# Moving weight conversions of a hybrid encoder layer to other steps of the GpSimd program

## The chip, the cores and the metric

The kernel runs on all 8 cores of one Trainium2 chip. Each core has its own stream of the prompt (4096 positions) and two short sample streams, reads the same weights, and exchanges nothing with the others. The metric is the device time of the slowest core.

## The reference

One layer of a streaming encoder. What matters of it, with the norms and residuals:

```python
D_MODEL, SEQ, BATCH, D_FF, CHUNK, WINDOW = 1024, 4096, 8, 2816, 64, 128

def swiglu(x, w_gate, w_up, w_down):
    return (jax.nn.silu(x @ w_gate) * (x @ w_up)) @ w_down

def layer_forward(x, mixer, norm_g, f1_g, f1_u, f1_d, w_in, ln_g, ln_b,
                  w_ba, w_bg, w_o, f2_g, f2_u, f2_d):
    x = x + 0.5 * rms_norm(swiglu(rms_norm(x, norm_g[0]), f1_g, f1_u, f1_d), norm_g[1])
    h = rms_norm(x, norm_g[2])
    q, k, v, u, gv, ga, gb = jnp.split(h @ w_in, SPLIT_POINTS, axis=-1)
    u = jax.nn.gelu(u, approximate=False)
    vn = layer_norm(jax.nn.gelu(gv, approximate=False), ln_g, ln_b)
    attn, gm, state = mixer(q, k, v, u, vn)
    merged = jax.nn.sigmoid(ga) * (attn @ w_ba) + jax.nn.sigmoid(gb) * (gm @ w_bg)
    x = x + rms_norm(merged @ w_o, norm_g[3])
    x = x + 0.5 * rms_norm(swiglu(rms_norm(x, norm_g[4]), f2_g, f2_u, f2_d), norm_g[5])
    return x, state
```

`mixer` is sliding-window attention with 16 query heads, 2 key heads, a sink for each head and a relative bias, and beside it a gate that mixes positions within chunks of 128. Inputs and weights are float32.

## The kernel before

A core works on tiles of 512 positions, in a list of stages (`STAGES`). Stages 0 to 2 (the first to third) run the first feed-forward on two tiles each, stage 3 (the fourth, `LONE`) on one tile and the sample rows. Then mixers and feed-forwards alternate: stage 4 is the first mixer (`FIRST_M`), stage 5 the down projection of the last first feed-forward, stage 6 (`FIRST_M + 2`) the second mixer, stage 7 the down projection of the first tile's second feed-forward, and so on. A mixer also carries the gate and up projections (`FG`, `FU`) of the feed-forward behind it, as filling between its attention steps.

TensorE computes in bf16, and all weights pass through `ring`, a buffer of six slots (`NSLOT`) of 512 KB. The weights are cut into 99 pieces (`PIECES`): 33 of the first feed-forward, 33 of the mixer, 33 of the second feed-forward (11 of gate, 11 of up, alternating, then 11 of down). The first 33 are converted on their way into the ring. The other 66 are converted once, from the float32 input to the bf16 scratch tensor `wsc` in DRAM. POOL (GpSimd) issues these conversions as DMAs on its own queue, q0 of the profile (`convert`, L1774): a gate or up piece is one DMA of 1024 rows of 256 elements (`wsc<-f2g`, `wsc<-f2u`), a down piece one of 512 rows of 512 (`wsc<-f2d`), and one of the down pieces is two of half the size. `convert_some(n)` converts the next n pieces in order. A conversion waits for the one eight before it.

SP issues everything else, on q1: the ring loads (`ring<-wsc`, L1942), each released when TensorE is done with the piece six before it; loads and stores of x (L1900, L1914); and the DMA transposes. In a mixer the attention works on 16 groups of heads and positions. For group g TensorE computes scores (step `S`); VectorE adds the bias and takes the row minima `nm` (step `N`, L1561); POOL makes `dsk` of them for two groups at a time (L1809); ScalarE takes exponentials into `Pb` (step `E`, L1203, two buffers); SP transposes them with a DMA (step `P`, L2188, `hbuf<-area`); TensorE multiplies with the values (step `V`, L829), for which POOL makes `dsum` (L1817), VectorE the reciprocal and the output (L1568, L1574). VectorE's `post` at L1682 takes a gate projection out of PSUM. The order of all these steps is a fixed list (`middle_steps`), which every engine walks through with its own part. POOL also multiplies the gate (step `D`, L1798) in the first part of a mixer.

Where the 66 conversions stand is written by hand:

```python
convert_some({1: 3 if j in (4, 8) else 2, 2: 3 if j % 3 == 2 else 2, 3: 0}[k])
```

for step j (0 to 10) of stage k, behind a wait for the gate projection `2 * j`: 24 pieces in the second stage, 25 in the third, none in the fourth. Seven more stand in the first mixer, behind the `dsum` of groups of two 1 to 7, and ten in the second, behind those of 0 to 7 and two at the end.

## Time and profile before

| | us |
|---|---|
| median of 3 runs | 2966.71 |
| lowest, highest | 2963.13, 3366.07 |
| profiled execution, device time | 2960.09 |
| its span on the slowest core (7) | 2958.6 |
| span of the other cores | 2944.7 to 2956.2 |
| TensorE busy on core 7 | 2898.3 |

The profiled execution's time is 1.5 us above its span. The profile is of core 7 where no other core is named. Starts are in microseconds from the span's start, and a row's bracket holds the engine's idle time before it and what ended it. TensorE's clock stands as a share of the full 2.4 GHz. DMA shares are of 16 engines; the packets of two queues can overlap in an engine, so that shares add up to more than 100%.

### The profile page before, as it was taken

Reading aid. Unit: us, or ns where it says so; the run is one execution under the profiler, and the core shown is the slowest. Engines: PE = TensorE matmul, PEld = TensorE weight load, DVE = VectorE, ACT = ScalarE, POOL = GpSimd, SP = SyncE. Lnnn points to the kernel's source line nnn. Section 1 sums busy time; section 2 is a strip of 40 time slices with the busy share of each in tenths; the row PEclk is TensorE's granted clock in tenths of the full one; section 3 lists DMA queues with packets and bytes.
Section 4 is the critical chain, followed back from the end, with each engine's and each line's share of the span. In section 5 each row is a group of like instructions: output and inputs, shape, how many; then the busy total and the mean of one; then the engine's idle time right before and its main releaser. Section 6 shows DMA issues by size and latency. Waiting matters only on the chain.

```text
span 2958.6 us, 48478 instructions; the slowest of 8 cores (2944.7 to 2958.6 us)
## 1 busy us (share of the span) xinstructions
PE 2898.3 (98%) x15972; PEld 1354.4 (46%) x15972; DVE 1372.7 (46%) x2463; ACT 973.0 (33%) x2518; POOL 290.4 (10%) x407
## 2 busy tenths in 40 slices
PE   6999999999999999999999999999999999999997
PEld 3444444444544444444444444444444444444453
DVE  4222222222345554663654664574475366456532
ACT  2211212211225325514513523542541451353221
POOL 1110120100001011010010110101101001020100
PEclk9999999999999999999999999999999999999999
DMA  9998999999899998999789779779788977868762
GB/s 193 224 177 207 226 160 209 204 193 180 261 240 203 216 243 255 235 254 276 182 218 274 188 192 274 215 189 244 252 191 228 267 185 217 238 156 187 214 200 94
DMA packets 515028, 633.29 MB, mean 214 GB/s; under 512 B 305296, under 2 KB 390912, under 8 KB 514656
## 3 DMA queue, kind: packets, MB, share of 16 engines
q1 hardware_dynamic: 413264, 578.01, 73.9%
q0 software_dynamic: 101520, 52.17, 16.0%
q8 instruction: 135, 2.21, 0.3%
q14 instruction: 109, 0.89, 0.1%
HBM read 548.23 MB, written 104.78 MB: 221 GB/s over the span
## 4 chain that ended last, share of the span: by engine, by line
PE 90%; DMA 4%; SPq 3%; ACT 2%; issue 1%; DVE 1%; DVEq 0%; POOL 0%; ACTq 0%; POOLq 0%
PE ps L651 56%; PE ps L754 18%; PE ps L1075 4%; PE ps L1033 4%; PE ps L914 4%; DMA ring<-wsc 2%; SPq L1922 2%; PE ps L829 1%; PE ps L807 1%; DMA hbuf<-area 1%; ACT area L1203 1%; PE ps L700 1%; DMA x<-xp 1%; PE ps L881 0%; DMA ring<-f1u 0%
## 5 line engine op out<-in xcount | busy, mean ns | idle before, releaser
L651 PE MATMUL ps<-hT,ring 128*128 128x512 bf16 x7264 | 1616.8, 379 | 11.1 <-DMA ring<-wsc 4.8
L651 PEld LDWEIGHTS ps<-hT,ring 128*128 128x128 bf16 x7264 | 695.4, 98 | 823.7 <-issue 20.9
L754 PE MATMUL ps<-ring,area 128*128 128x512 bf16 x2904 | 630.7, 379 | 2.5 <-DVE area L1401 1.1
L754 PEld LDWEIGHTS ps<-ring,area 128*128 128x128 bf16 x2904 | 283.2, 98 | 347.2 <-issue 8.3
L1146 ACT ACTIVATE junk<-ps 128x512 bf16<-128x512 f32 (+1 forms) x198 | 117.2, 599 | 813.7 <-PE ps L754 483.4
L1449 DVE TENSOR_TENSOR area<-ps,sgt 128x512 bf16<-128x512 f32 x220 | 125.2, 589 | 405.8 <-PE ps L651 366.5
L1203 ACT ACTIVATE area<-sgt,nm 128x256 bf16<-128x256 f32 (+1 forms) x512 | 251.1, 494 | 98.3 <-DVE nm L1561 76.4
L1155 ACT ACTIVATE sgt<-ps 128x512 f32<-128x512 f32 x220 | 108.4, 515 | 435.9 <-PE ps L651 415.6
L1401 DVE TENSOR_TENSOR post<-ps,gpoF 128x512 f32<-128x512 f32 x104 | 68.2, 687 | 384.8 <-ACT junk L1146 348.3
L1682 DVE SCALAR_TENSOR_TENSOR post<-post,ps 128x512 f32<-128x512 f32 x176 | 119.9, 685 | 200.1 <-ACT post L1303 200.0
L651 PE MATMUL ps<-area,ring 128*128 128x512 bf16 x864 | 197.1, 381 | 0.0
L1552 DVE TENSOR_TENSOR sgt<-ps,x 128x1024 f32<-128x1024 f32 (+1 forms) x128 | 150.6, 1200 | 76.4 <-PE ps L807 76.4
L1303 ACT ACTIVATE post<-ps 128x512 f32<-128x512 f32 x176 | 103.1, 591 | 236.4 <-PE ps L651 236.4
L1561 DVE TENSOR_REDUCE nm<-sgt 128x4 f32<-128x1028 f32 (+1 forms) x128 | 151.3, 1197 | 0.0
L1691 DVE SCALAR_TENSOR_TENSOR area<-post,ps 128x512 bf16<-128x512 f32 x176 | 117.6, 682 | 32.7 <-PE ps L651 31.7
L1416 DVE SCALAR_TENSOR_TENSOR x<-post,rpost,x 128x1024 f32<-128x1024 f32 x80 | 98.4, 1279 | 69.8 <-DMA x<-x2d 58.4
L651 PEld LDWEIGHTS ps<-area,ring 128*128 128x128 bf16 x864 | 84.2, 98 | 100.6 <-issue 2.2
L1128 ACT ACTIVATE junk<-x 128x1024 bf16<-128x1024 f32 x96 | 101.0, 1052 | 83.9 <-DVE x L1416 46.6
L1809 POOL TENSOR_TENSOR dsk<-nm,sink 128x8 f32<-128x8 f32 x64 | 12.7, 199 | 1124.1 <-DVE nm L1561 1124.1
L1075 PE MATMUL ps<-ring,area 128*128 128x512 bf16 x512 | 112.3, 379 | 0.0
L914 PE MATMUL ps<-ring,hT 128*128 128x512 bf16 x512 | 112.3, 379 | 0.0
L1033 PE MATMUL ps<-area,ring 128*128 128x512 bf16 x512 | 112.3, 379 | 0.0
(180 smaller groups left out, 1852.8 us busy)
## 6 DMA issues: line engine op xcount, KB each, us to landing
ring<-wsc SPq DMA_DIRECT2D x660, 512.0 KB, 5.1
x<-x1d SPq DMA_DIRECT2D x16, 2048.0 KB, 11.7
x<-xp SPq DMA_DIRECT2D x13, 2048.0 KB, 17.3
wsc<-ring SPq DMA_DIRECT2D x33, 512.0 KB, 10.6
x2d<-x SPq DMA_DIRECT2D x32, 512.0 KB, 6.4
yp<-x SPq DMA_DIRECT2D x32, 512.0 KB, 5.0
x1d<-x SPq DMA_DIRECT2D x28, 512.0 KB, 11.3
x<-x2d SPq DMA_DIRECT2D x7, 2048.0 KB, 13.6
```

The costliest lines, as they stand in the source:

```text
L651: ins = e.matmul(out=out, lhsT=ring[:, slot, kc * 256 + lc * 128:kc * 256 + (lc + 1) * 128], rhs=rhs_of(kc), start=(kc == 0), stop=(kc == 7))
L754: ins = e.matmul(out=down_bank(k, i, half, tt), lhsT=actsp[:, fc * 64:fc * 64 + 128] if tl.sample else act[:, fc, tt * 128:tt * 128 + 128] ...
L914: ins = e.matmul(out=out, lhsT=hT[:, kc, tt * 128:(tt + 1) * 128], rhs=ring[:, slot, kcl * 512:(kcl + 1) * 512], start=(kc == 0), stop=(kc ...
L1033: ins = e.matmul(out=bank(k, 1, c % 4), lhsT=ring[:, slot, kc * 256 + (c % 2) * 128:kc * 256 + (c % 2 + 1) * 128], rhs=AT[:, kc, :], start ...
L1075: ins = e.matmul(out=down_bank(k, i, half, tt), lhsT=mTsp[:, kc * 64:kc * 64 + 128] if i else mT[:, kc, tt * 128:tt * 128 + 128], rhs=ring ...
L1146: e.activation(out=out[:tl.P, :], in_=down_bank(k, i, half, tt)[:tl.P, :], func=AF.Square, accum_out=pss[:tl.P, half, c:c + 1]).then_inc(S ...
L1203: ins = e.activation(out=Pb[:, g % 2, h4 * 256 + lo:(h4 + 1) * 256], in_=negS[:, g % 2, h4, lo:256], func=AF.Exp, scale=-1.0, bias=nm[:, u ...
L1449: e.tensor_tensor(out=out, in0=up_at, in1=sg, op=ALU.mult).then_inc(S["act"], up("act", k, i, fc))
L1552: e.tensor_tensor(out=negS[:, g % 2, :, lo:256].rearrange("p (c h) x -> p c h x", c=2), in0=pair.rearrange("p (h c x) -> p c h x", c=2, h= ...
L1561: e.tensor_reduce(out=nm[:, u, 4 * p:4 * p + 4], in_=negS[:, g % 2, :, lo:257], axis=mybir.AxisListType.X, op=ALU.min).then_inc(S["ttr"], ...
L1682: e.scalar_tensor_tensor(out=t2b[:, i % 4, :], in0=t2b[:, i % 4, :], scalar=1.0, in1=rot_bank(k, (kind, i)), op0=ALU.add, op1=ALU.mult).th ...
L1691: e.scalar_tensor_tensor(out=actx[:, i, :], in0=t2b[:, i % 4, :], scalar=0.5, in1=rot_bank(k, (kind, i)), op0=ALU.mult, op1=ALU.mult).then ...
```

## The change

The third stage converts two pieces at each of its 11 steps, 22 in place of 25. The fourth converts one at each of steps 5, 7 and 9. The first mixer still converts seven: one behind the wait for the last gelu of u, and one behind each `dsk` of groups 1, 3, 5, 7, 9 and 11. The second still converts ten, in the same places, but two behind the `dsk` of groups 1, 5 and 9. No conversion stands behind a `dsum` any more, and none behind the twelfth group (index 11). Nothing else is changed, and the pieces keep their order.

```diff
--- before.py
+++ after.py
@@ -139,6 +139,7 @@
 LONE = FIRST_M - 1
 CONST = FIRST_M - 2
 LAST_F1 = FIRST_M + 1
+SECOND_M = FIRST_M + 2
 
 
 def subtiles(k):
@@ -1792,6 +1793,8 @@
                     w.wait_ge("xst%d" % (LONE % 2), LONE)
                     e.memset(Pb, 0.0).then_inc(S["setup"], up("setup", "Pb"))
                 w.wait_ge("ugelu", k, 0, 7)
+                if k in (FIRST_M, SECOND_M):
+                    convert_some(1)
                 for kind, i in middle_steps(st):
                     if kind == "D":
                         w.wait_ge("gadd", k, 0, i)
@@ -1809,6 +1812,8 @@
                         e.tensor_tensor(out=dsk[:, i // 2 % 2, :, :], in0=nm[:, u:u + 2, 4 * p:4 * p + 4],
                                         in1=sink[:, 4 * p:4 * p + 4].unsqueeze(1).to_broadcast([128, 2, 4]),
                                         op=ALU.add).then_inc(S["dsk"], up("dsk", k, i // 2))
+                        if k in (FIRST_M, SECOND_M) and i < 12:
+                            convert_some(2 if k == SECOND_M and i % 4 == 1 else 1)
                     elif kind == "V":
                         p, u = group_of(2 * i)
                         w.wait_ge("esx", k, i)
@@ -1816,10 +1821,6 @@
                             w.wait_ge("den", k, i - 1)
                         e.tensor_tensor(out=dsum[:, :, :], in0=den[:, u:u + 2, 4 * p:4 * p + 4], in1=esx[:, i % 2, :, :],
                                         op=ALU.add).then_inc(S["dsum"], up("dsum", k, i))
-                        if k == FIRST_M + 2 or k == FIRST_M and i:
-                            convert_some(1)
-                if k == FIRST_M + 2:
-                    convert_some(2)
                 if not st.last:
                     w.wait_ge("score", k, 15)
                     e.tensor_copy(out=kbd[:, :, 0:128], in_=kbd[:, :, 512:640]).then_inc(S["carry"], up("carry", k, "k"))
@@ -1874,7 +1875,7 @@
                     e.memset(wsb[0:64, :, 64:128], 0.0).then_inc(S["setup"], up("setup", "ws"))
                 for j in range(11):
                     w.wait_ge("gate", k, 0, 2 * j)
-                    convert_some({1: 3 if j in (4, 8) else 2, 2: 3 if j % 3 == 2 else 2, 3: 0}[k])
+                    convert_some({1: 3 if j in (4, 8) else 2, 2: 2, 3: 1 if j in (5, 7, 9) else 0}[k])
             for k, st in enumerate(STAGES):
                 if st.ph == "M":
                     mixer(k)
```

On POOL, at the head of the first mixer, before (`area` is here `Pb` in the memset, and the gate `uT` at L1798):

```order
L1793 MEMSET area 128x2080
L1809 TENSOR_TENSOR dsk<-nm,sink 128x8
L1798 TENSOR_TENSOR area<-post,area 128x512 x4
L1809 TENSOR_TENSOR dsk<-nm,sink 128x8
L1798 TENSOR_TENSOR area<-post,area 128x512 x4
L1817 TENSOR_TENSOR dsum<-den,esx 128x8
```

The same place after, with line numbers 1 to 5 higher:

```order
L1794 MEMSET area 128x2080
L1775 DMA wsc<-f2g 1024x1x256
L1812 TENSOR_TENSOR dsk<-nm,sink 128x8
L1775 DMA wsc<-f2u 1024x1x256
L1801 TENSOR_TENSOR area<-post,area 128x512 x4
L1812 TENSOR_TENSOR dsk<-nm,sink 128x8
L1775 DMA wsc<-f2g 1024x1x256
L1801 TENSOR_TENSOR area<-post,area 128x512 x4
```

A conversion now stands ahead of the first `dsk`, and one behind each `dsk`; before, the first stood behind the second `dsum`.

On POOL, at the end of the first mixer's attention, before (the copies carry keys and values to the next mixer):

```order
L1817 TENSOR_TENSOR dsum<-den,esx 128x8
L1774 DMA wsc<-f2g 1024x1x256
L1809 TENSOR_TENSOR dsk<-nm,sink 128x8
L1817 TENSOR_TENSOR dsum<-den,esx 128x8
L1774 DMA wsc<-f2u 1024x1x256
L1817 TENSOR_TENSOR dsum<-den,esx 128x8
L1774 DMA wsc<-f2d 512x1x512
L1825 COPY kbd<-kbd 128x2x128
```

The same place after; its first row is the `dsk` of group 11:

```order
L1812 TENSOR_TENSOR dsk<-nm,sink 128x8
L1775 DMA wsc<-f2d 512x1x512
L1822 TENSOR_TENSOR dsum<-den,esx 128x8
L1812 TENSOR_TENSOR dsk<-nm,sink 128x8
L1822 TENSOR_TENSOR dsum<-den,esx 128x8
L1812 TENSOR_TENSOR dsk<-nm,sink 128x8
L1822 TENSOR_TENSOR dsum<-den,esx 128x8 x2
L1826 COPY kbd<-kbd 128x2x128
```

The last conversion, now of a down piece too, stands ahead of four `dsum` and two `dsk`, where it stood behind them all.

On POOL, at the head of the second mixer, before:

```order
L1809 TENSOR_TENSOR dsk<-nm,sink 128x8
L1798 TENSOR_TENSOR area<-post,area 128x512 x4
L1809 TENSOR_TENSOR dsk<-nm,sink 128x8
L1798 TENSOR_TENSOR area<-post,area 128x512 x4
L1817 TENSOR_TENSOR dsum<-den,esx 128x8
L1774 DMA wsc<-f2d 512x1x512
L1809 TENSOR_TENSOR dsk<-nm,sink 128x8
L1817 TENSOR_TENSOR dsum<-den,esx 128x8
```

The same place after:

```order
L1775 DMA wsc<-f2d 512x1x512
L1812 TENSOR_TENSOR dsk<-nm,sink 128x8
L1775 DMA wsc<-f2d 512x1x512 x2
L1801 TENSOR_TENSOR area<-post,area 128x512 x4
L1812 TENSOR_TENSOR dsk<-nm,sink 128x8
L1775 DMA wsc<-f2d 512x1x512
L1801 TENSOR_TENSOR area<-post,area 128x512 x4
L1822 TENSOR_TENSOR dsum<-den,esx 128x8
L1812 TENSOR_TENSOR dsk<-nm,sink 128x8
L1775 DMA wsc<-f2d 128x2x512 x2
L1775 DMA wsc<-f2d 512x1x512
```

Four conversions (rows of L1775) now stand ahead of the second group of four gate products, where the first stood behind them.

## Rows read from the trace of the kernel before

**Rows 1.** The page's first part: busy time, share of the span, instructions

```profile
PE 2898.3 (98%) x15972; PEld 1354.4 (46%) x15972; DVE 1372.7 (46%) x2463; ACT 973.0 (33%) x2518; POOL 290.4 (10%) x407
```

**Rows 2.** Cores: span and mean granted clock of cores 4 and 7

```profile
core 4: 2956.2 us, clock 0.998
...
core 7: 2958.6 us, clock 0.996
```

**Rows 3.** Core 7, TensorE's waits: us in total, times, longest

```profile
PE ps L651 <- DMA ring<-wsc: 4.8, 2, 4.5
...
PE ps L829 <- DMA hbuf<-area: 3.5, 1, 3.5
PE ps L651 <- DVE post L1682: 2.6, 2, 1.8
```

**Rows 4.** Core 7, TensorE in order: start, length, tiles, idle before

```profile
641.34 76.22 PE L754 MATMUL ps<-ring,area 128*128 128x512 bf16 x352
...
725.86 3.57 PE L651 MATMUL ps<-hT,ring 128*128 128x512 bf16 x8 [4.46 <-DMA ring<-wsc]
...
861.84 1.95 PE L881 MATMUL ps<-ring,hT 128*128 128x128 bf16 x32
...
1110.09 1.95 PE L881 MATMUL ps<-ring,hT 128*128 128x128 bf16 x32
...
1151.02 5.34 PE L651 MATMUL ps<-hT,ring 128*128 128x512 bf16 x24 [0.34 <-DMA ring<-wsc]
...
1349.57 1.95 PE L881 MATMUL ps<-ring,hT 128*128 128x128 bf16 x32
```

**Rows 5.** Core 4, TensorE in order, the same places and one transpose's wait

```profile
650.73 76.22 PE L754 MATMUL ps<-ring,area 128*128 128x512 bf16 x345
...
863.99 1.95 PE L881 MATMUL ps<-ring,hT 128*128 128x128 bf16 x32
...
1024.44 0.39 PE L829 MATMUL ps<-Vaug,hbuf 128*128 128x64 bf16 x8 [1.40 <-DMA hbuf<-area]
...
1106.05 1.95 PE L881 MATMUL ps<-ring,hT 128*128 128x128 bf16 x32
...
1347.12 1.95 PE L881 MATMUL ps<-ring,hT 128*128 128x128 bf16 x32
```

**Rows 6.** Core 7, two stretches: busy by engine, granted clock, DMA, GB/s

```profile
717.40:730.00 12.60, 8.14 (x51) 3.67 (x50) 4.08 (x18) 2.20 (x8) 0.00 (x0) 0.76 0.81 277
1027.00:1070.50 43.50, 43.50 (x201) 19.54 (x201) 22.14 (x40) 4.80 (x14) 10.15 (x9) 0.96 0.91 253
```

**Rows 7.** Core 7, conversions' queue q0 from 620 and from 680, 20 us each

```profile
q0 software_dynamic: 3384, 1.71, 83.2%
...
q0 software_dynamic: 2380, 1.20, 57.2%
```

**Rows 8.** Transposes: all; the one of 1012.4; the POOL issue before it

```profile
hbuf<-area SPq DMA_TRANSPOSE x128, 4.5
...
hbuf<-area SPq DMA_TRANSPOSE x1, 14.4
...
1007.02 0.83 POOL L1774 DMA_DIRECT2D wsc<-f2u  x1 [0.31 <-issue]
```

**Rows 9.** Second mixer: last gelu, q1 from 1141, ring load, q0 1178 to 1290

```profile
1139.77 0.60 ACT L1255 ACTIVATE area<-ps 128x512 bf16<-128x512 f32 x1 [1.13 <-PE ps L651]
...
q1 hardware_dynamic: 709, 2.64, 100.7%
...
1134.88 15.90 DMA ring<-wsc
...
q0 software_dynamic: 5296, 5.24, 32.6%
```

**Rows 10.** Fourth stage: ring load issued at 779.2, and SP's issue at 794.22

```profile
ring<-wsc SPq DMA_DIRECT2D x1, 512.0 KB, 12.7
...
794.22 0.32 SPq L1942 DMA_DIRECT2D ring<-wsc  x1
```

## The prediction

> **What bounds the kernel now.** I read the page's first part, then the cores side by side, then what TensorE waited for, and only then the DMA queues. TensorE is busy in 98% of the span [rows 1], so all that an edit of the conversions can win or lose is TensorE's idle time, 2958.6 - 2898.3 = 60 us in all, and the stretches in which it runs under the higher of its two clock levels. The cores share no work, and the metric is the slowest of eight: core 7 with 2958.6 us, core 4 next with 2956.2 [rows 2]. A gain on core 7 alone ends after 2.4 us.
>
> Core 7 waits for its weight ring 4.8 us, once 4.5 us long, for one transpose 3.5 us, and for VectorE's `post` 2.6 us in two pieces [rows 3]. Their places: the ring wait stands at 725.86, just behind the start of the fourth stage [rows 4], and on cores 1, 5 and 6 too, not on core 4. From the start of the third stage's down projection to the first mixer core 7 takes 861.84 - 641.34 = 220.5 us [rows 4], core 4 takes 863.99 - 650.73 = 213.3 us [rows 5]. So this wait costs 7.2 us: 4.5 of idle, and the rest because the granted clock is 0.76 in the 12.6 us around it [rows 6], the lower level of 1.2 GHz for part of that stretch. Core 4 has lost its own time earlier (it begins that projection 9.4 us after core 7), in a place that the change doesn't touch.
>
> The first mixer takes 1110.09 - 861.84 = 248.25 us on core 7, the second 1349.57 - 1110.09 = 239.48 [rows 4]; on core 4 it is 242.06 and 241.07 [rows 5]. So 8.8 us are lost in core 7's first mixer. 3.5 of them are the wait for the transpose, whose landing took 14.4 us where the median of all 128 is 4.5 [rows 8]; 43.5 x 0.04 = 1.7 more is the clock of 0.96 behind it [rows 6]; 2.6 are the two waits for `post`.
>
> **Part 1: three conversions fewer in the third stage.** It converts 22 pieces in place of 25. In 20 us of it the conversions' queue moves 3384 packets at 83.2% of the 16 engines [rows 7]; a piece has 1024 packets, so these are 3.3 pieces, 5.0 us of all engines for each, and 15 us for three. In the 20 us from 680 that queue still holds 57.2% [rows 7], 11.4 us of engine time, and this is when the ring load is in flight on which TensorE waits at 725.86. Taking 15 us from a backlog that still has some 11 in that stretch empties it before the load is issued. The load is 4.5 us late. I take the wait and its clock loss as gone, -7.2 us on core 7 (bounds: 0, if the two large transfers ahead of it on SP's own queue are cause enough, and -7.2), and 0 on core 4, which has no such wait.
>
> **Part 2: three single ones in the fourth stage**, at steps 5, 7 and 9. POOL does nothing else there, so the issue, under a microsecond each, costs nothing; the 5 us of engine time do. They go in beside ring loads which already take 12.7 us to land, with a load of x ahead of them [rows 10]. That load lands at 779.2 + 12.7 = 791.9, and SP issues the fifth load behind it at 794.22 [rows 10], which is when TensorE turns to this piece: 2.3 us are left. The conversion of step 7 comes at the same time. With 5.0 us spread over some 20, a load of 12.7 us is later by 12.7 x 0.25 = 3.2 us, and TensorE waits 3.2 - 2.3 = 0.9 us on core 7. Bounds: 0 and 5.0 - 2.3 = 2.7. Core 4's load has more left, and I take 0 there.
>
> **Part 3: the first mixer.** Seven conversions as before, but now the first comes behind the last gelu of u, the second behind the first `dsk`, and the last behind `dsk` of group 11; the two that came with the sixth and seventh values are gone. POOL's own order isn't critical: `dsum` of a group now stands behind a conversion of under 1 us, but its reader on VectorE, the reciprocal, follows only behind the next pair of scores. What counts is the transposes. The one that took 14.4 us was issued at 1012.4, 5 us behind a conversion at 1007.02 [rows 8], with the next on its heels. With nothing converted behind group 11, it should land in some 5 us as in the mixers without conversions. So its wait and the clock loss go: 3.5 + 1.7 = 5.2 us on core 7, 1.4 us on core 4 [rows 5]. The waits for `post` (2.6 us) come in the middle of this mixer, beside conversions that hardly move, and I leave them in. Bounds: 0, if the earlier ones now heap up, and 7.8 with these gone too. Behind the gelu one meets ring loads that are late anyway, as in part 4; its price I bound by that, 0 to 3.6, and take 0, since TensorE waits for no load there now.
>
> **Part 4: the second mixer.** Ten pieces of the down projection, none behind the twelfth group in place of three transfers there. It loses nothing to them now: core 7 takes 239.48 us with or without a pair of conversions 4 us apart. What is new is the first one. The last gelu of u ends at 1139.77 + 0.60 = 1140.4 [rows 9], so the conversion goes out then. At that point SP's queue alone keeps the engines 100.7% busy in the 9 us from 1141, and the ring load of 1134.88 takes 15.9 us [rows 9]: it lands at 1150.78, and TensorE already waits 0.34 us for it [rows 4]. Ten pieces cost 32.6% of 112 us [rows 9], 3.65 us each. If all of it falls before the load lands, TensorE waits 3.65 us longer; if the conversion finds gaps, 0. The load has 10 us left then, so most of the conversion falls ahead of its landing; I take 2.5 us on both cores. The next two, behind the first `dsk`, come when that knot is loosening: 0.
>
> In the same place the Trainium skill ("DMA: Bandwidth & Descriptors", section "Queues, rings and completion order") says that each engine goes round between the queues that have work, one packet of each at a time. By that rule the conversion doesn't wait for gaps, and the sum would have 3.65 in place of 2.5 here; no row of the trace before has both queues active at that point.
>
> **The sum**, against the profiled execution. Core 7: 2958.6 - 7.2 + 0.9 - 5.2 + 2.5 = 2949.6. Core 4: 2956.2 - 0 + 0 - 1.4 + 2.5 = 2957.3. The slowest core is now core 4, and the span falls by 1.3 us. The profiled time was 2960.09, 1.5 above its span, and becomes 2958.8. The median of the timed runs is 2966.71, 6.6 above the profiled one; its executions have more such waits somewhere, so where a core like 7 is the slowest the gain is larger. I take 2.7 us off the median and not 1.3: **2964 us**. A measurement of this kernel can tell about 2% from no change, and this is 0.1%.
>
> **Rivals.**
> A: nothing is paid for the new places. The conversion at 1140.4 hides, the fourth stage's too. For it: six slots in the ring. Against: the 100.7% [rows 9]. Core 4 would be at 2956.2 - 1.4 = 2954.8; where a core like 7 decides, the gain is up to 7.2 + 5.2 = 12.4. That gives 2963 down to 2954; I put 2959.
> B, slower: the conversion at the head of the mixers. Place: the ring loads issued at 1134.88 and around it. Price: core 4's second mixer is at 241.07 and so already 1.6 us late; 3.65 on top makes one wait of over 4 us, and such a wait cost core 7 7.2 us in all at 725.86, that is 2.7 of clock besides. 2956.2 - 1.4 + 3.65 + 2.7 = 2961.2, 2.6 above now; if the first mixer's head pays 2 to 3.6 too, 2965, or 6 above. It decides from the point where the load's delay passes the 1.4 that core 4 gains. That gives 2969 to 2973. For it: both ring loads there have nothing left; against: only one light conversion of 512 rows is in flight. The skill's turn-by-turn rule would lead here; the price above is worked out without it.
> C: the change doesn't do what it says: the wait at 725.86 stays, as it hangs on the large writes and reads ahead of it on SP's queue, and core 7 stays at 2958.6 - 5.2 + 2.5 + 0.9 = 2956.8, beside core 4. That is 1 us under now: 2965 in the median, no other number than the forecast, with another profile.
> D: pairs of conversions in the second mixer hold up the transposes of groups 5 and 9 as the single heavy ones do in the first (8.8 us lost at most there): +3 to +8, 2970 to 2975.
>
> **How the numbers follow.** The forecast 0.42, A 0.2, B 0.2, C 0.1, D 0.08. All cases lie within 1% of 2966.71. From 2954 (A with a core like 7) to 2974 (B and most of D) leaves out about 0.15. Faster by over 2% would need 59 us, as much as all of TensorE's idle time: 0.01; slower by over 2%, 0.01; within, 0.98.
>
> **What would show it.** In the profile after: no ring wait, or one under 1 us, near 720 on cores 1, 5, 6 and 7, and a clock of 1.00 there; q0 near nothing from 690 on (part 1). A ring wait of about 1 us near 790 on cores 6 and 7 (part 2). In the first mixer no wait for `hbuf<-area`, its last transposes landing in 5 to 7 us, a length near 243 us on the worst core (part 3). In the second mixer a ring wait of 2 to 4 us some 40 us behind its start on most cores, and none if A is right (part 4). The prediction fails if the slowest core's early losses, ahead of the third stage, differ by more than these few microseconds from run to run, or if the waits at the mixers' heads bring the lower clock with them.

## The result, and the profile after

The changed kernel takes 2985.56 us (median of 20 runs, lowest 2976.48), the kernel before 2965.73 in the same comparison (20 runs, lowest 2958.63). The ratio is 1.0065, 95% interval 1.0042 to 1.0088: slower by 19 us (12 to 26), inside the 2% that are called no change, and outside my range of 2954 to 2974. Ratios here and below rest on undisturbed executions; the medians of all executions also hold some in which a group of cores ran slower, so I compare ratios only.

The page, its first part, for core 1, now the slowest:

```profile
PE 2905.2 (97%) x15972; PEld 1356.3 (45%) x15972; DVE 1371.8 (46%) x2463; ACT 973.5 (33%) x2518; POOL 290.6 (10%) x407
```

Cores, span and granted clock:

```profile
core 1: 2983.2 us, clock 0.993
...
core 4: 2972.2 us, clock 0.995
...
core 7: 2974.5 us, clock 0.994
```

The slowest core's span grew by 2983.2 - 2958.6 = 24.6 us; core 4 went up by 16.0 and core 7 by 15.9 [rows 2]. TensorE's waits on core 1, its four largest causes outside the first stage and the down projections (total, times, longest):

```profile
PE ps L652 <- DMA ring<-wsc: 11.5, 3, 6.8
PE ps L652 <- DVE post L1683: 6.4, 3, 4.2
PE ps L830 <- DMA hbuf<-area: 4.1, 1, 4.1
PE ps L652 <- ACT area L1287: 4.0, 2, 3.8
```

Against [rows 3] the ring waits went from 4.8 to 11.5, those for VectorE's `post` from 2.6 to 6.4, and one for ScalarE's part of the gate (L1287) is new. Where they are, TensorE in order on core 1:

```profile
648.36 76.22 PE L755 MATMUL ps<-ring,area 128*128 128x512 bf16 x352
...
800.72 3.57 PE L652 MATMUL ps<-hT,ring 128*128 128x512 bf16 x8 [6.79 <-DMA ring<-wsc]
...
871.17 1.95 PE L882 MATMUL ps<-ring,hT 128*128 128x128 bf16 x32
...
1111.87 1.95 PE L882 MATMUL ps<-ring,hT 128*128 128x128 bf16 x32
...
1151.12 5.20 PE L652 MATMUL ps<-hT,ring 128*128 128x512 bf16 x16 [2.22 <-DMA ring<-wsc]
1158.79 5.34 PE L652 MATMUL ps<-hT,ring 128*128 128x512 bf16 x24 [2.47 <-DMA ring<-wsc]
1181.78 3.50 PE L652 MATMUL ps<-hT,ring 128*128 128x512 bf16 x8 [3.80 <-ACT area L1287]
1214.10 3.61 PE L652 MATMUL ps<-hT,ring 128*128 128x512 bf16 x16 [1.74 <-DVE post L1683]
1249.21 0.39 PE L830 MATMUL ps<-Vaug,hbuf 128*128 128x64 bf16 x8 [4.07 <-DMA hbuf<-area]
1253.84 6.33 PE L652 MATMUL ps<-hT,ring 128*128 128x512 bf16 x22 [4.24 <-DVE post L1683]
...
1374.72 0.44 PE L882 MATMUL ps<-ring,hT 128*128 128x128 bf16 x5
```

The same four stretches as in [rows 4, 5], taken in this way on all eight cores, give the loss. The first is from the start of the third stage's down projection to the start of the fourth's (the fourth's to the first mixer is 52.4 us everywhere); a mixer runs from its first row of L882 to that of the next.

| us | before, mean of cores (lowest to highest) | after | difference of means |
|---|---|---|---|
| start to third stage's down projection | 645.1 (641.3 to 651.1) | 646.5 (641.3 to 650.7) | +1.4 |
| third stage's to fourth's down projection | 164.1 (160.8 to 168.1) | 166.7 (162.8 to 170.4) | +2.6 |
| first mixer | 241.7 (239.9 to 248.3) | 240.6 (239.9 to 241.8) | -1.1 |
| second mixer | 239.9 (239.5 to 241.1) | 254.8 (249.7 to 262.9) | +14.9 |
| third mixer | 239.5 | 239.5 | 0 |
| rest | 1369.1 | 1369.0 | -0.1 |

The second mixer is 15 of the 18 us, and 262.9 - 240.6 = 22.3 of the 29.1 by which core 1 itself grew. Two windows that answer to [rows 6], then the whole second mixer of core 1 (length, PE, PEld, DVE, ACT, POOL busy, granted clock, DMA share, GB/s):

```profile
713.00:729.00 16.00, 16.00 (x90) 7.51 (x89) 7.34 (x20) 6.87 (x20) 0.00 (x0) 1.00 0.57 198
797.00:815.00 18.00, 14.28 (x97) 6.68 (x98) 4.61 (x10) 2.06 (x7) 0.83 (x1) 0.74 0.96 254
1111.87:1374.72 262.85, 244.31 (x1305) 112.81 (x1304) 133.69 (x238) 96.51 (x255) 30.80 (x45) 0.97 0.94 227
```

Behind the start of the fourth stage the wait is gone and the clock is at 1.00; 75 us later there is another wait, with 0.74 around it. In the second mixer 262.85 - 244.31 = 18.5 us are idle, and the rest of the 23 above 239.5 is the clock of 0.97.

**What happens in the second mixer.** The queues and landing times (median) in 1142 to 1240 of core 1 after:

```profile
q0 software_dynamic: 4764, 4.72, 38.7%
...
ring<-wsc SPq DMA_DIRECT2D x21, 512.0 KB, 10.7
...
hbuf<-area SPq DMA_TRANSPOSE x10, 11.5
```

The same window and core with the second mixer's conversions back in their old places (experiment m1_back):

```profile
q0 software_dynamic: 2656, 2.62, 19.7%
ring<-wsc SPq DMA_DIRECT2D x25, 512.0 KB, 6.1
...
hbuf<-area SPq DMA_TRANSPOSE x12, 6.5
```

With 1.8 times the converted bytes, ring loads and transposes take almost 1.8 times as long (10.7 to 6.1, 11.5 to 6.5). The chain of waits shows how that reaches TensorE (start, length, what; from 1162.99 and from 1235.29):

```profile
1162.99 15.95 DMA hbuf<-area
...
1179.50 1.66 ACT area L1204 x7
1181.16 0.49 ACT area L1287
...
1181.78 3.50 PE ps L652 x8
...
1235.29 13.78 DMA hbuf<-area
...
1252.42 0.49 ACT post L1304
...
1253.01 0.70 DVE post L1683
...
1253.84 6.33 PE ps L652 x22
```

A transpose takes 16 us. Only then is its `Pb` buffer free, and ScalarE, which waits for that before the exponentials of two groups later (L1204), has the gate's activations (L1287, L1304) behind them in its order. VectorE's `post` waits for those, and TensorE for the PSUM that `post` empties. So the wait "for ScalarE" at 1181.78 and the two "for VectorE" are waits for a DMA, two or three steps back. On core 7 before, the same chain from 1140 to 1260 is 83% TensorE, and no transpose is on it.

**What happens in the fourth stage.** SP's issues on core 1 after:

```profile
763.59 0.50 SPq L1915 DMA_DIRECT2D x1d<-x  x1
...
781.95 0.37 SPq L1901 DMA_DIRECT2D x<-x1d  x1
782.41 0.78 SPq L1943 DMA_DIRECT2D ring<-wsc  x1
```

POOL's conversion of step 5, between them:

```profile
765.45 0.83 POOL L1775 DMA_DIRECT2D wsc<-f2u  x1 [126.70 <-PE ps L652]
```

How long the store issued at 763.59 and this conversion took to land (last column):

```profile
x1d<-x SPq DMA_DIRECT2D x1, 512.0 KB, 18.3
...
wsc<-f2u POOLq DMA_DIRECT2D x1, 512.0 KB, 20.9
```

SP's next load of x reads what that store writes, so SP, which issues in order, waits until the store has landed: 763.59 + 18.3 = 781.9, and the load goes out at 781.95. The ring loads stand behind it in SP's program. Before, the store took 14.9 us on core 7, the load of x went out at 778.74 and the ring load at 779.2 [rows 10]. Then the ring load itself takes 18.1 us in place of 12.7. It is late from both sides.

late4 (below) has the same three conversions later and no such wait. Against it, in the mean of the eight cores, the load of x goes out 3.3 us later and the ring load behind it takes 17.0 us in place of 12.0. TensorE turns to that piece 4.3 us after late4's loads have landed, so 3.3 + 5.0 - 4.3 = 4.0 us of waiting is my estimate, and the eight waits are 4.2 us in the mean. Neither delay by itself would have made more than 1 us.

### The profile page after: what moved, and what is told of

The parts are those of the page before. It is cut to its first block, busy times and chain, and to the rows that moved or that the text cites. A ratio compares the mean times of both kernels' runs of the same rounds, so it can differ in the third digit from the quotient of the medians.

```text
span 2983.2 us, 48478 instructions; the slowest of 8 cores (2957.9 to 2983.2 us)
## 1 busy us (share of the span) xinstructions
PE 2905.2 (97%) x15972; PEld 1356.3 (45%) x15972; DVE 1371.8 (46%) x2463; ACT 973.5 (33%) x2518; POOL 290.6 (10%) x407
## 4 chain that ended last, share of the span: by engine, by line
PE 87%; DMA 6%; SPq 3%; ACT 2%; issue 1%; DVE 1%; DVEq 0%; ACTq 0%; POOL 0%; POOLq 0%
PE ps L652 53%; PE ps L755 19%; PE ps L1076 4%; PE ps L1034 4%; PE ps L915 4%; DMA hbuf<-area 2%; SPq L1923 2%; DMA ring<-wsc 1%; PE ps L830 1%; PE ps L808 1%; ACT area L1204 1%; DMA ring<-f1g 1%; DMA x<-xp 1%; DMA hT<-post 1%; PE ps L882 0%
## 5 line engine op out<-in xcount | busy, mean ns | idle before, releaser
L652 PE MATMUL ps<-hT,ring 128*128 128x512 bf16 x7264 | 1622.0, 380 | 26.0 <-DMA ring<-wsc 11.5
L1204 ACT ACTIVATE area<-sgt,nm 128x256 bf16<-128x256 f32 (+1 forms) x512 | 251.1, 493 | 107.0 <-DVE nm L1562 73.7
L1304 ACT ACTIVATE post<-ps 128x512 f32<-128x512 f32 x176 | 103.2, 591 | 243.4 <-PE ps L652 237.8
L1812 POOL TENSOR_TENSOR dsk<-nm,sink 128x8 f32<-128x8 f32 x64 | 12.7, 199 | 1047.4 <-DVE nm L1562 1047.4
```

The source lines that it names most:

```text
L652: ins = e.matmul(out=out, lhsT=ring[:, slot, kc * 256 + lc * 128:kc * 256 + (lc + 1) * 128], rhs=rhs_of(kc), start=(kc == 0), stop=(kc == 7))
L1204: ins = e.activation(out=Pb[:, g % 2, h4 * 256 + lo:(h4 + 1) * 256], in_=negS[:, g % 2, h4, lo:256], func=AF.Exp, scale=-1.0, bias=nm[:, u ...
```

## The experiments

All ran in five rounds with the kernel before on the same chip; ratios are to that, with their 95% interval. The kernels came in four groups (A to D), each on one chip at one time (A and D on chips with the same number); lengths are means of the eight cores (lowest to highest) of the profiled execution, and I compare them within a group where I can.

**Undo one part each (group A).** m1_back puts the second mixer back:

```diff
-                if k in (FIRST_M, SECOND_M):
+                if k == FIRST_M:
                     convert_some(1)
...
-                        if k in (FIRST_M, SECOND_M) and i < 12:
-                            convert_some(2 if k == SECOND_M and i % 4 == 1 else 1)
+                        if k == FIRST_M and i < 12:
+                            convert_some(1)
...
                                         op=ALU.add).then_inc(S["dsum"], up("dsum", k, i))
+                        if k == SECOND_M:
+                            convert_some(1)
...
+                if k == SECOND_M:
+                    convert_some(2)
```

> The changed kernel with the ten conversions of the second mixer back behind the dsum steps; third and fourth stage and first mixer stay changed. Theory M (the second mixer is the cause): its length falls from 250 to 263 us back to 239.5 to 241 on all cores, and the time falls by 12 to 18 us against the changed kernel, to within 6 us of the kernel before (ratio 0.999 to 1.002). Theory F (the fourth stage is the cause): the second mixer's length may fall, but the slowest core stays over 10 us above the kernel before, since the ring wait near 795 and its clock loss are left. Rival C (a core-to-core or run-to-run effect): no stretch of the trace changes clearly.

Measured: 0.9982 (0.9962 to 1.0001); second mixer 241.5 (239.5 to 244.5). The whole loss against the kernel before is gone.

ffn_back puts the third and fourth stage back:

```diff
-  2: 2, 3: 1 if j in (5, 7, 9) else 0}[k])
+  2: 3 if j % 3 == 2 else 2, 3: 0}[k])
```

> The changed kernel with the third stage back at 25 conversions and the fourth at none; both mixers stay changed. Theory F: the ring wait near 795 (1.9 to 6.8 us) is gone, the one near 725 (up to 4.5 us) is back on some cores, and the time falls by 5 us or more. Theory M: the second mixer stays at 250 to 263 us, and the time stays 10 to 20 us above the kernel before (ratio 1.004 to 1.007).

Measured: 1.0073 (1.0052 to 1.0094). The wait behind the start of the fourth stage is back on all eight cores, near 733 to 747 and 1.5 to 13.9 us long, and the one near 795 is gone: 171.1 us (166.1 to 179.2) for this stretch, where m1_back, with the fourth stage as changed, has 170.2. The two places cost about the same. Second mixer 259.1.

m0_back puts the first mixer back, with no conversion at its head or behind its `dsk` and this one:

```diff
                                         op=ALU.add).then_inc(S["dsum"], up("dsum", k, i))
+                        if k == FIRST_M and i:
+                            convert_some(1)
```

> The changed kernel with the seven conversions of the first mixer back behind the dsum steps. If the first mixer's move is the gain that I took it for, its length goes from 240 to 242 us back to 240 to 248 on single cores, with a wait for hbuf<-area near its end on one or two, and the time rises by 0 to 5 us (ratio against before 1.006 to 1.009). If the first mixer's seven early conversions also feed a backlog into what follows, the second mixer gets shorter here; theories M and F both say that it stays at 250 to 263.

Measured: 1.0048 (1.0027 to 1.0069); first mixer 240.8 (239.9 to 243.6), with the new places 240.5 and 240.7 in the other two. Its place makes no difference that these runs show. Second mixer 260.9.

**Take the second mixer apart.** m1_headless (group A) moves its head conversion behind the `dsk` of group 13 and keeps the pairs:

```diff
-                if k in (FIRST_M, SECOND_M):
+                if k == FIRST_M:
                     convert_some(1)
...
-                        if k in (FIRST_M, SECOND_M) and i < 12:
-                            convert_some(2 if k == SECOND_M and i % 4 == 1 else 1)
+                        if k in (FIRST_M, SECOND_M) and i < 12 or k == SECOND_M and i == 13:
+                            convert_some(2 if k == SECOND_M and i % 4 == 1 and i < 12 else 1)
```

> The changed kernel with one conversion moved: the one at the head of the second mixer (behind the last gelu of u) now stands behind the dsk of group 13. Theory H (the head conversion starts it): the ring waits at 1146 to 1159 (3 to 6 us a core) shrink to the 0 to 2 us of the kernel before, and the second mixer is 5 to 10 us shorter than in the changed kernel, about 243 to 250 us. Theory P (two conversions at once, behind the dsk of groups 1, 5 and 9): the later waits for post, area and hbuf stay as they are, and the mixer stays above 248 us on most cores. Both can hold in part; the lengths say in what shares.

Measured: 1.0032 (1.0011 to 1.0054); second mixer 251.3 (246.8 to 257.2), 8 to 10 us less than 259.1 and 260.9 beside it on this chip. Core 1 waits for no ring load there, and cores 4, 5 and 6 for 2.3 to 2.7 us in all, much as in m1_back (up to 3.1). The rest stays, on core 1 for ScalarE, `post` and a transpose:

```profile
1177.69 2.42 PE L652 MATMUL ps<-hT,ring 128*128 128x512 bf16 x8 [2.26 <-ACT area L1287]
...
1245.64 0.58 PE L830 MATMUL ps<-Vaug,hbuf 128*128 128x64 bf16 x8 [4.14 <-DMA hbuf<-area]
1250.29 14.06 PE L652 MATMUL ps<-hT,ring 128*128 128x512 bf16 x56 [4.06 <-DVE post L1683]
```

m1_singles (group B) keeps the head and splits the pairs: one behind each `dsk` up to group 13, two at the end.

```diff
-                        if k in (FIRST_M, SECOND_M) and i < 12:
-                            convert_some(2 if k == SECOND_M and i % 4 == 1 else 1)
+                        if k in (FIRST_M, SECOND_M) and i < 12 or k == SECOND_M and i == 13:
+                            convert_some(1)
...
+                if k == SECOND_M:
+                    convert_some(2)
```

> The changed kernel with the pairs of the second mixer taken apart: one conversion at its head and one behind the dsk of each of groups 1 to 13 (odd), two behind the last dsum. The one at the head stays. Theory P (two at once hold up the transposes): the waits for post and for hbuf<-area behind 1190 shrink, and the mixer falls from 255 to 262 us to 243 to 250. Theory H (the head conversion starts a backlog that the rest inherits): the ring waits at the head stay, 3 to 6 us, and the mixer stays above 250 us. With the run without a head conversion (251.3 us in the mean of the cores) the two should add up: head about 8 us, pairs about 10.

Measured: 1.0021 (1.0000 to 1.0041); second mixer 243.7 (240.4 to 245.9). Head ring waits of 2 to 4 us are left on most cores.

m1_singles_headless (group C): as m1_singles, with no conversion at the head and one behind all eight `dsk`.

```diff
-                if k in (FIRST_M, SECOND_M):
+                if k == FIRST_M:
                     convert_some(1)
...
+                        if k == FIRST_M and i < 12 or k == SECOND_M:
+                            convert_some(1)
```

> The changed kernel, with the second mixer's ten conversions as one behind each dsk and two at the end, and none at its head. If pairs and head are separate costs that add up, the second mixer comes down to 239.5 to 241 us on every core and the head's ring waits (2 to 4 us near 1150) go too; ratio about 0.998 to 1.000. Rival: the place behind dsk (ahead of the exponentials and transposes of the same groups) costs by itself, against behind dsum: the second mixer stays at 243 or more, with waits for a transpose or for post in its middle.

Measured: 0.9986 (0.9969 to 1.0003); second mixer 242.3 (239.5 to 246.7), as with the old places behind `dsum` (241.5, group A; 242.0 in best_guess and 242.2 in fourth_early, group C). So the place behind `dsk` costs nothing in itself that shows. The head conversion is worth some 1.4 us here (243.7 - 242.3, across two chips) and 8 to 10 with the pairs. Its cost and theirs don't add up: it depends on what else is under way. Hence the last pair of runs, group D.

m1_dense_singles: no two together, but as many early as in the changed kernel.

```diff
                             S["gm"], up("gm", k, 0, i))
+                        if k == SECOND_M and i in (1, 5):
+                            convert_some(1)
...
-                        if k in (FIRST_M, SECOND_M) and i < 12:
-                            convert_some(2 if k == SECOND_M and i % 4 == 1 else 1)
+                        if k == FIRST_M and i < 12 or k == SECOND_M and i < 14:
+                            convert_some(1)
```

> The changed kernel, with the second mixer's ten conversions one at a time: at its head, behind the dsk of groups 1, 3, 5, 7, 9, 11 and 13, and behind the gate products 1 and 5, so that six pieces are still issued up to group 5, as in the changed kernel, but no two together. If the pairs as such cost (two transfers together ahead of the same groups' transposes): second mixer 243 to 245 us, as with singles. If it is how many pieces come in the first 55 us: 250 to 256 us in the mean of the cores, with ring waits near 1150, waits for ScalarE near 1180, and a ratio of 1.004 to 1.007.

Measured: 1.0033 (1.0018 to 1.0049); second mixer 251.8 (247.0 to 255.4). Core 5, all in the first 80 us of it:

```profile
1142.93 3.61 PE L652 MATMUL ps<-hT,ring 128*128 128x512 bf16 x16 [2.19 <-DMA ring<-wsc]
1149.92 7.03 PE L652 MATMUL ps<-hT,ring 128*128 128x512 bf16 x24 [3.38 <-DMA ring<-wsc]
...
1174.29 2.91 PE L652 MATMUL ps<-hT,ring 128*128 128x512 bf16 x8 [3.49 <-ACT area L1287]
```

m1_pairs_late: pairs behind groups 5, 9 and 13, none at the head, so four early pieces.

```diff
-                        if k in (FIRST_M, SECOND_M) and i < 12:
-                            convert_some(2 if k == SECOND_M and i % 4 == 1 else 1)
+                        if k == FIRST_M and i < 12 or k == SECOND_M and i < 14:
+                            convert_some(2 if k == SECOND_M and i in (5, 9, 13) else 1)
```

> The changed kernel, with no conversion at the second mixer's head and pairs behind the dsk of groups 5, 9 and 13, singles behind those of 1, 3, 7 and 11: four pieces up to group 5 in place of six. If pairs as such cost: second mixer 248 to 255 us in the mean, with waits for transposes near 1200 to 1250. If it is how many pieces come early: 241 to 245 us, ratio 0.999 to 1.002.

Measured: 1.0022 (1.0009 to 1.0036); second mixer 247.1 (240.8 to 255.5). Core 1, behind a ring wait of 2.1 us at 1145 nothing over 1 us until 1200, then:

```profile
1201.40 3.61 PE L652 MATMUL ps<-hT,ring 128*128 128x512 bf16 x16 [2.34 <-DVE post L1683]
...
1239.53 14.76 PE L652 MATMUL ps<-hT,ring 128*128 128x512 bf16 x56 [4.24 <-DVE post L1683]
```

m1_dense_singles came out as its second case said (early pieces), but for a ratio just below the range named; m1_pairs_late lies between its two cases. Both expectations named one cause, and there are two of a kind. Side by side (pieces issued up to and with group 5's `dsk`, for m1_back with the `dsum` right behind it; the two at the very end of some aren't counted as a pair):

| kernel | early pieces | pairs | second mixer, mean us | group |
|---|---|---|---|---|
| changed, m0_back, ffn_back | 6 | 3 | 254.8, 260.9, 259.1 | its own, A, A |
| m1_headless | 5 | 3 | 251.3 | A |
| m1_dense_singles | 6 | 0 | 251.8 | D |
| m1_pairs_late | 4 | 3 | 247.1 | D |
| m1_singles | 4 | 0 | 243.7 | B |
| m1_singles_headless | 3 | 0 | 242.3 | C |
| m1_back | 2, behind `dsum` | 0 | 241.5 | A |

From four early pieces to six it is 8 us more without pairs (243.7 to 251.8) and 8 to 14 with them; the pairs add 3 us to four early pieces (243.7 to 247.1) and 3 to 9 to six. The groups ran at different times and mostly on different chips, so only the direction and rough size of these steps are shown, and the 3 us of the pairs don't show in the times at all (1.0021 for m1_singles, 1.0022 for m1_pairs_late). Each kernel has its waits where its conversions are close together: in the first 55 us behind the last gelu, or at 1200 to 1245. What counts is how many bytes are converted in a stretch, as the two share the 16 engines with the ring loads and transposes.

**The third and fourth stage.** third_early (group B) is the kernel before, with its three triples of the third stage at steps 0, 1 and 2:

```diff
-  2: 3 if j % 3 == 2 else 2, 3: 0}[k])
+  2: 3 if j < 3 else 2, 3: 0}[k])
```

> The kernel before with one edit: the three steps of the third stage that convert three pieces are its steps 0, 1 and 2 in place of 2, 5 and 8. 25 pieces there, none in the fourth stage, both mixers as before. If the wait at the start of the fourth stage comes from the conversions still in flight at the end of the third, it is smaller: the stretch from the third stage's down projection to the fourth's takes 160.8 to 166 us on all cores, where the kernel before has up to 168. A rival is that a piece moved earlier makes no difference, because each conversion also waits for the one eight before it and the queue has a backlog from the middle of the stage on: then the wait stays. In both cases the time is within 5 us of before.

Measured: 0.9994 (0.9982 to 1.0007); the stretch takes 161.7 (160.8 to 163.9). The wait near 725 is at most 2.4 us here. m0_early, next, has the same edit and still 4.0 us on core 3 and 5.9 in two pieces on core 2, and its stretch takes 163.6 (160.8 to 167.5). So the late conversions of the third stage do have a part in that wait, and some of the 6 to 7 us that four cores lost there comes back without any conversion in the fourth stage, but the time of the slowest core hardly moves. In the eleven kernels with 22 pieces in the third stage one core of the 88 waits 1 us or more near 725 (2.1 us, in m1_back).

m0_early (group B): third_early with the first mixer's seven in their new places.

```diff
+                if k == FIRST_M:
+                    convert_some(1)
...
+                        if k == FIRST_M and i < 12:
+                            convert_some(1)
...
-                        if k == FIRST_M + 2 or k == FIRST_M and i:
+                        if k == FIRST_M + 2:
```

> The kernel before with the first mixer's conversions in their new places and the third stage's triple steps at 0, 1 and 2; fourth stage without conversions, second mixer as before. If the first mixer's move is a gain, its length is 239.9 to 241.5 us on all cores, where before single cores take up to 248, and the time is 3 to 8 us below the kernel before (ratio 0.997 to 0.999). If it isn't, the ratio is that of the run with the third stage's edit alone.

Measured: 0.9999 (0.9982 to 1.0016); first mixer 240.8 against 240.3 in third_early. No gain.

late4 (group B): m1_back with the fourth stage's three at steps 8, 9 and 10:

```diff
-  2: 2, 3: 1 if j in (5, 7, 9) else 0}[k])
+  2: 2, 3: 1 if j >= 8 else 0}[k])
```

> Third stage 22, first mixer as changed, second mixer as before, and the fourth stage's three conversions at its steps 8, 9 and 10 in place of 5, 7 and 9. Theory S (the conversion of step 5 delays the landing of the last x1d store, on which SP waits ahead of a load of x, with the ring loads queued behind): with nothing converted until that load is issued, the ring wait near 800 (3.4 to 9.5 us) falls to 0 to 2.5 us, and the stretch from the third stage's down projection to the fourth's from 166 to 176 us to 161 to 165. Theory X (any conversion beside the load of x makes the ring loads late by its share of the engines): the wait moves but stays above 2 us on most cores. With theory S the time is 5 us or more below the kernel before on the same chip.

Measured: 0.9994 (0.9949 to 1.0040), an interval too wide to show the 5 us that I expected; the stretch takes 160.8 us on every one of the eight cores, no ring wait in it. SP on core 1:

```profile
762.84 0.50 SPq L1919 DMA_DIRECT2D x1d<-x  x1
...
777.06 0.37 SPq L1905 DMA_DIRECT2D x<-x1d  x1
```

The store's landing:

```profile
x1d<-x SPq DMA_DIRECT2D x1, 512.0 KB, 14.2
```

762.84 + 14.2 = 777.0, and the load of x goes out at 777.06. The first conversion comes at 787.8, when that load is nearly in.

fourth_early (group C): the same with steps 1, 2 and 3.

```diff
-  2: 2, 3: 1 if j in (5, 7, 9) else 0}[k])
+  2: 2, 3: 1 if j in (1, 2, 3) else 0}[k])
```

> Third stage 22 pieces, fourth one at each of steps 1, 2 and 3, first mixer as changed, second as before. If the ring wait near 795 comes from a conversion that lies beside the last store of x, on which SP waits before it issues the x load and the ring loads behind it, then steps 1 to 3 avoid that wait but meet the tail of the third stage's load: from the third stage's down projection to the fourth's 161 to 165 us, with a wait near 730 to 750 and none near 795. If any conversion in the fourth stage costs its engine time wherever it stands, 165 to 170 us with waits near 795 or later.

Measured: 0.9998 (0.9982 to 1.0014); the stretch takes 171.3 (169.0 to 174.1), the wait near 783 to 793 is 5.8 to 9.8 us, and there is none over 1.2 us before it. TensorE's wait on core 1, and what SP issued ahead of it:

```profile
791.42 3.57 PE L652 MATMUL ps<-hT,ring 128*128 128x512 bf16 x8 [9.80 <-DMA ring<-wsc]
...
769.75 0.38 SPq L1905 DMA_DIRECT2D x<-xp  x1
770.22 1.27 SPq L1947 DMA_DIRECT2D ring<-wsc  x1
```

The landing of the fourth store of x, issued at 750.16, and of the ring load of 770.22:

```profile
x1d<-x SPq DMA_DIRECT2D x1, 512.0 KB, 19.5
...
ring<-wsc SPq DMA_DIRECT2D x1, 512.0 KB, 21.0
```

My expectation was wrong in its place, since I took steps 1 to 3 to lie ahead of the stores, and they begin there. The mechanism holds, at an earlier load of x: the fourth store lands at 750.16 + 19.5 = 769.7, and SP's load of x from the input goes out at 769.75, where the changed kernel has it at 758.07. The ring load right behind it goes out at 770.22 and lands at 791.2, and that ends TensorE's wait. It is so on all eight cores: this load of x goes out 116.8 to 120.0 us behind the start of the third stage's down projection, against 108.0 to 110.9 in the changed kernel, and the ring load behind it takes 17.2 to 21.0 us. Here too both are late, the issue and the landing. By the other case late4 should have waited too, as it converts as much.

**The best of it (group C).** best_guess is the kernel before, both mixers as they were, with late4's line.

```diff
-  2: 3 if j % 3 == 2 else 2, 3: 0}[k])
+  2: 2, 3: 1 if j >= 8 else 0}[k])
```

> The kernel before with one change: the third stage converts 22 pieces, the fourth one at each of its steps 8, 9 and 10; both mixers as before. The theory so far (ring waits near 725 come from the third stage's load, those near 795 from the store that SP waits for) says: third stage's down projection to the fourth's takes 160.8 us on all eight cores, both mixers 240 to 242 and 239.5, span of the slowest core some 3 to 6 us below that of before, ratio 0.998 to 0.999. Rival: what the slowest core loses is then lost elsewhere, since three more engine loads now stand in the first mixer's head: first mixer 243 to 248 on some core, ratio 1.000.

Measured: 0.9970 (0.9957 to 0.9983), 9 us faster than before, where I expected 3 to 6; the stretch again 160.8 on all eight cores, first mixer 240.9 (239.9 to 244.3), second 242.0 (239.5 to 246.4). It beats both kernels, though not on every core: the profiled core 1 lost 7 us in the second mixer, to a ring wait of 3 us among others.

## Why the prediction was wrong

**The bound** was read rightly: what counts is TensorE's idle time and the clock around it, on the slowest of eight.

**Part 1** holds as a mechanism. The wait at 725.86 is gone on all cores, the clock there is 1.00 in place of 0.76 around it, ffn_back brings the wait back, and in third_early and m0_early it is smaller with the conversions moved forward alone. In the 20 us from 690, when the late ring load goes out, the conversions' queue held 33.7% of the engines on core 7 before and moves nothing on core 1 now. Rival C is out. The -7.2 us were spent again 75 us later.

**Part 2** failed: the forecast was 0.9 us on core 7 and 0 on core 4, the profile after has waits of 1.9 to 6.8 us near 795 on all eight cores, 4.3 on core 4. I priced the conversion of step 7 as a share of the engines, 3.2 us against a slack of 2.3. Measured against late4 the share is 5.0 us and the slack 4.3, which by themselves would have left 0.7 us of waiting. The step that failed is a wait that I left out, 3.3 us in the mean: I overlooked the conversion of step 5. It lies beside the last store of x, for which SP waits in its own order before the load of x and the ring loads behind it. The 778.74 of that load in the trace before was the landing of the store (763.80 + 14.9 = 778.7), and could have been read there. late4, fourth_early and best_guess bear this out: no conversion beside a store that SP waits for and no wait of TensorE, or more of them beside an earlier store and a longer wait. No run delays the store alone, so the split into 3.3 and 5.0 us is read from the traces and not from an experiment.

**Part 3** was right in what the mixer would look like (240 to 242 us, below the 243 forecast) and wrong in what that is worth. The -5.2 us on core 7 were that core's loss in one profiled execution. With the old places the first mixer took 239.9 to 243.6 us in m0_back, with the new ones up to 245.2 in m1_dense_singles, and m0_early does not beat third_early. The mean over the eight cores, which I did not take, is 241.7 before and 240.6 after: 1.1 us.

**Part 4** is the step that made the forecast fail: +2.5 us foreseen, some +15 in the mean and +22 on core 1 measured. Two of its statements were wrong. "It loses nothing to them now" was read from two conversions 4 us apart that were the first of that mixer, 70 us into it; the changed kernel has issued six with its second pair, 84 us into it. And "the next two, behind the first `dsk`: 0" put two more beside ring loads that were already late. I priced the head against ring loads alone (rival B, 3.65 and the clock) and the pairs against transposes alone (rival D, 3 to 8), each as if the other weren't there; the table shows that they feed one backlog. B and D together would have given 2972 to 2981, still short.

The Trainium skill ("DMA: Bandwidth & Descriptors", section "Queues, rings and completion order") has each engine take turns between the queues with work, a packet each. The trace agrees in direction: the ring loads issued from 1140.44 to 1142 land in a median of 19.8 us, against 15.9 for the one late before [rows 9]. For the head alone the 2.5 us of the sum were near in size. Core 1 has two ring waits there. The first, 2.2 us at 1151, isn't the head conversion's: it ended with a ring load that went out at 1138.12, ahead of the conversion at 1142.76, and took 12.9 us, and m1_back has 2.1 us in the same place. The second, 2.5 us at 1159, has no counterpart on core 1 of m1_back; two more conversions were in flight by then. It is 3.5 to 3.9 us on four other cores, and none on three. What the term left out are the transposes and all that came behind.

**The sum.** Core 4, forecast at 2957.3, came to 2972.2, and core 7, forecast at 2949.6, to 2974.5. How much of core 1's 6 us ahead of the third stage's down projection (642.3 before, 648.4 after) is chance can't be told from two executions; its waits over 1.2 us all lie ahead of 460 us, before the third stage converts anything, and the mean of the cores moved by 1.4. Also open is why the second mixer loses 18 to 19 us in group A (against m1_back) and 15 in the first comparison with the same conversions. Group A was slower ahead of any difference, too: ffn_back takes 651.9 us in the mean to the third stage's down projection, the kernel before, with the same conversions up to there, 645.1.

## What to carry to other kernels

Count what a background queue moves in each stretch of some 50 us and hold it against what that stretch had before; a transfer that hides alone says nothing about the sixth. Ahead of a move, look for an in-order queue that waits for a landing near the new place: what it delays is everything behind it, and the later landing comes on top of the transfer's share of the engines. And take a term's value from all the cores, since the waits of the slowest one are partly that execution's.

## What the runs showed of the hardware

A DMA transpose holds SP's queue for longer when conversions are dense. One of those on core 1 after:

```profile
1162.99 8.20 SPq L2189 DMA_TRANSPOSE hbuf<-area  x1
```

From 1140 to 1260 such an issue takes 1.3 us in the median and 2.65 at most on core 7 before, 1.3 and 2.74 in m1_back; in the changed kernel it is 2.3 in the median, and seven take 4 us or more. The ring loads behind such an issue start later too: the one above ends at 1162.99 + 8.20 = 1171.19, and the next ring load goes out at 1171.28.
